# Another order of the first loads, casts and constants, and one reordering per chunk, in a RetNet and HGRN2 layer

**Profiler page.** How to read it: one execution, slowest core, us unless ns; L and a number is a source line. 1 busy time by engine, 2 the same in 40 slices (tenths; PEclk the granted TensorE clock), 3 DMA queues, 4 the chain that set the end, 5 groups by cost and what they waited for, 6 DMA issues and landing times.

```text
span 940.3 us, 18128 instructions; the slowest of 8 cores (936.4 to 940.3 us)
## 1 busy us (share of the span) xinstructions
PE 881.3 (94%) x5986; PEld 522.9 (56%) x5986; DVE 425.9 (45%) x634; ACT 445.7 (47%) x819; POOL 292.6 (31%) x307
## 2 busy tenths in 40 slices
PE   2558999999999999899999999999999999999996
PEld 2226666666676666565446544654456445644762
DVE  3372666767666666521125322541166225721512
ACT  4454877777777765442126411551254124521421
POOL 0020556555644454232005310441045103610220
PEclk9768999999999999899999999999999999999999
DMA  8982299999996007658466984589559955884693
GB/s 254 332 268 66 30 140 115 146 127 132 144 114 121 7 1 251 243 179 291 177 219 223 294 302 175 190 302 308 191 177 309 321 205 191 258 302 168 221 315 124
DMA packets 36989, 186.56 MB, mean 198 GB/s; under 512 B 4514, under 2 KB 6818, under 8 KB 22436
## 3 DMA queue, kind: packets, MB, share of 16 engines
q1 hardware_dynamic: 32020, 166.54, 53.4%
q0 software_dynamic: 4880, 18.88, 17.1%
HBM read 186.45 MB, written 36.70 MB: 237 GB/s over the span
## 4 chain that ended last, share of the span: by engine, by line
PE 73%; DMA 10%; ACT 5%; issue 5%; DVE 5%; POOL 1%; SPq 1%; DVEq 0%; ACTq 0%; POOLq 0%
PE ps L1029 25%; PE ps L1009 24%; PE ps L713 7%; DMA xt<-x 5%; PE ps L905 5%; PE ps L723 4%; DMA wf<-w_in 4%; PE ps L976 1%; DVE rt L1178 1%; PE ps L924 1%; POOL Sr L604 1%; PE ps L719 1%; PE ps L880 1%; PE ps L949 1%; DVE rt L1177 1%
## 5 line engine op out<-in xcount | busy, mean ns | idle before, releaser
L1029 PE MATMUL ps<-wring,aT 128*128 128x512 bf16 x1088 | 240.1, 379 | 0.0
L1009 PE MATMUL ps<-h2T,wring 128*128 128x384 bf16 (+1 forms) x1488 | 233.7, 317 | 0.0
L684 POOL TENSOR_TENSOR aT<-rl 128x384 bf16<-128x384 f32 (+1 forms) x96 | 83.7, 873 | 367.0 <-ACT rl L1686 366.5
L1009 PEld LDWEIGHTS ps<-h2T,wring 128*128 128x128 bf16 x1488 | 144.3, 98 | 81.5
L1029 PEld LDWEIGHTS ps<-wring,aT 128*128 128x128 bf16 x1088 | 106.0, 98 | 125.2
L1686 ACT ACTIVATE rl<-ps 128x384 f32<-128x384 f32 (+1 forms) x192 | 89.5, 471 | 142.5 <-PE ps L1009 138.3
L723 PE MATMUL ps<-win,ogT 128*128 128x512 bf16 x544 | 136.7, 398 | 15.7 <-ACT win L1452 8.2
L713 PE MATMUL ps<-ogT,win 128*128 128x256 bf16 x1024 | 126.0, 279 | 14.4 <-ACT win L1452 6.6
L713 PEld LDWEIGHTS ps<-ogT,win 128*128 128x128 bf16 x1024 | 99.6, 100 | 33.9 <-issue 19.8
L1339 DVE TENSOR_TENSOR aT<-rl 128x384 bf16<-128x384 f32 (+1 forms) x96 | 61.7, 646 | 115.0 <-ACT rl L1686 114.4
L723 PEld LDWEIGHTS ps<-win,ogT 128*128 128x128 bf16 x544 | 51.5, 101 | 79.5 <-issue 29.1
(11 more groups left out here) (153 smaller groups left out, 1109.0 us busy)
## 6 DMA issues: line engine op xcount, KB each, us to landing
wring<-wu_s SPq DMA_DIRECT2D x48, 1024.0 KB, 5.0
wring<-wd_s SPq DMA_DIRECT2D x48, 1024.0 KB, 9.4
wf<-w_in SPq DMA_DIRECT2D x16, 1024.0 KB, 12.0
xt<-x SPq DMA_DIRECT2D x17, 512.0 KB, 19.1
Xb<-x SPq DMA_DIRECT2D x17, 512.0 KB, 10.6
y<-Xb SPq DMA_DIRECT2D x17, 512.0 KB, 9.5
wu_s<-w_up POOLq DMA_DIRECT2D x8, 1024.0 KB, 23.9
wd_s<-w_down POOLq DMA_DIRECT2D x8, 1024.0 KB, 43.6
```

Of the source, the lines that this page charges most:

```text
L684: g.tensor_tensor(out=aT[:, f, 0:n], in0=rl[m % 4][:, 0:n], in1=rl[m % 4][:, 0:n], op=ALU.mult).then_inc(g_aT, 1)
L1009: mm = pe.matmul(ps[bank][:, 0:n], lhsT=wup[w % NR][:, kc, (f % 4) * 128:(f % 4 + 1) * 128], rhs=h2T[:, kc, 0:n], start=kc == 0, stop=kc == 7)
L1029: mm = pe.matmul(ps[2 * l + half], lhsT=aT[:, 4 * q + f, l * 128:(l + 1) * 128], rhs=wdn[w % NR][:, f, half * 512:(half + 1) * 512], start ...
```

**Old kernel.**

| what | value |
|---|---|
| time, median of 3 runs | 943.59 us (941.35 to 1078.98) |
| time of the profiled execution | 941.86 us |
| span of the slowest core in it | 940.3 us (all cores 936.4 to 940.3) |
| TensorE busy | 881.3 us, 94% |
| VectorE, ScalarE, GpSimd busy | 425.9, 445.7, 292.6 us |
| TensorE busy from 0 to 80 us | 3.38, 12.93, 11.61, 12.57 us in four stretches of 20 us |
| TensorE busy from 100 to 340 us | 39.16, 39.06, 38.86, 38.52, 38.74, 39.19 us in six stretches of 40 us |
| moved by DMA from 40 to 60 and from 60 to 80 us | 307 and 205 GB/s |

**Reference program.**

```
x -> h = rmsnorm(x) @ w_in          # 1024 -> 8 column groups of 512
RetNet heads : rotary(q), rotary(k), per-head decay, chunkwise recurrence
HGRN2 heads  : f = lb + (1-lb)*sigmoid(hf);  S_t = diag(f_t) S_{t-1} + (1-f_t) outer i_t
each head    : rmsnorm(o) * silu(gate), then concat @ w_out, residual add
MLP          : relu(rmsnorm(x) @ w_up)^2 @ w_down, residual add, final rmsnorm
outputs      : y of prompt and samples, final states of both kinds
```

**Change tried.** The loads stand in another order: the constants other than `gtab` come after the last piece of w_in, `x` tile 4 before them, `gtab` alone after `x` tile 2, and one more piece of w_in goes ahead of each of `x` tiles 2 and 3. The scan masks (512 KB) are no longer loaded; GpSimd writes them with three memsets. In the beginning VectorE and ScalarE have their casts and their work on tiles 0 and 1 in another order, and the square and scaling of tile 4 are moved into step 2. In every step `values_ret(s)` stands ahead of `gated_hg(j)` on VectorE.

```diff
@@
             load_x_mixer(1)
             for n in range(1, 6):
                 load_win(n)
-            load_consts(((gtab, gtab_d), (masks, masks_d), (scanm, scanm_d), (nwT, nwT_d), (epsr[0:2], epsr_d), (rowm, rowm_d)), d_cst)
             load_cs(0)
-            for n in range(6, 9):
+            for n in range(6, 10):
                 load_win(n)
             load_x_mixer(2)
-            for n in range(9, 12):
+            load_consts(((gtab, gtab_d),), d_gt)
+            for n in range(10, 13):
                 load_win(n)
             load_x_mixer(3)
-            for n in range(12, 16):
+            for n in range(13, 16):
                 load_win(n)
+            load_x_mixer(4)
+            load_consts(((nwT, nwT_d), (masks, masks_d), (epsr[0:2], epsr_d), (rowm, rowm_d)), d_cst)
             load_cs(1)
-            for i in range(4, NT):
+            load_cs(2)
+            for i in range(5, NT):
                 load_x_mixer(i)
                 if i % 2 == 0:
                     load_cs(i // 2)
@@
             g.memset(Sbr, 0.0).then_inc(g_init, 1)
             g.memset(ones, 1.0).then_inc(g_init, 1)
             g.memset(Sbh[1], 0.0).then_inc(g_init, 1)
+
+            g.memset(scanm, 1.0).then_inc(g_scanm, 1)
+            g.wait_ge(g_scanm, 1)
+            g.memset(scanm[:, 0, :].rearrange("p (n t) -> p n t", t=64)[:, :, 0:1], 0.0).then_inc(g_scanm, 1)
+            g.memset(scanm[:, 1, :].rearrange("p (n t) -> p n t", t=8)[:, :, 0:1], 0.0).then_inc(g_scanm, 1)
             def stage(n):
                 if n < 8:
                     g.dma_start(out=wu_s[n].rearrange("p (a k) n -> p a (k n)", a=2), in_=w_up[n, :, :, 0:ROW]).then_inc(d_stu, 16)
@@
                 g.tensor_tensor(out=ogT[:, j, 4:8, :], in0=heads(t1h), in1=heads(rsh),
                                 op=ALU.mult).then_inc(g_ogh, 1)
 
-            g.wait_ge(d_cst, 16 * NCST)
             rotated_q(0)
             rotated_q(1)
             rotated_k(0)
             rotated_k(1)
+            g.wait_ge(d_gt, 16)
+            g.wait_ge(d_cst, 16 * NCST)
             g.wait_ge(v_win, 16 - len(CAST_ACT))
             g.wait_ge(a_win, len(CAST_ACT))
             for s in range(2, 18):
@@
             normed(0)
             cast_win(0)
             normed(1)
-            for n in range(1, 4):
-                cast_win(n)
+            cast_win(1)
+            cast_win(2)
             decay(0)
+            cast_win(3)
             decay(1)
             cast_win(4)
             cast_win(6)
-            v.wait_ge(d_cst, 16 * NCST)
+            v.wait_ge(g_scanm, 3)
             scan(0)
             rotary(0, 0)
+            scan(1)
+            cast_win(8)
             rotary(1, 0)
-            cast_win(8)
-            scan(1)
             kt_qt(0)
             rotary(0, 1)
+            kt_qt(1)
+            cast_win(10)
             rotary(1, 1)
-            cast_win(10)
             normed(2)
-            kt_qt(1)
+            v.wait_ge(d_gt, 16)
             values_ret(0)
+            cast_win(12)
             values_ret(1)
-            cast_win(12)
             normed(3)
             cast_win(14)
-            normed(4)
+            v.wait_ge(d_cst, 16 * NCST)
             for s in range(2, 17):
                 j = s - 2
                 first_half = s % 2 == 0
@@
                 mask_hg(j)
                 state_ret(j)
                 state_hg(j, 0)
+                if s == 2:
+                    normed(4)
                 gated_ret(j)
                 if first_half:
                     scan(s)
@@
                     rotary(s, 0)
                     rotary(s, 1)
                 state_hg(j, 1)
+                values_ret(s)
                 gated_hg(j)
-                values_ret(s)
                 if s + 3 < NT:
                     normed(s + 3)
 
@@
             cast_win(5)
             silu_q(0)
             silu_q(1)
-            cast_win(7)
             a.preload_act_table_set("natural_log_exp_and_others")
             log_f(0)
             log_f(1)
+            cast_win(7)
+            exp_f(0)
             cast_win(9)
-            exp_f(0)
+            exp_f(1)
             square_x(2)
             cast_win(11)
-            exp_f(1)
             square_x(3)
             copy_vph(0)
             copy_vph(1)
             cast_win(13)
             copy_hT(2)
-            square_x(4)
+            cast_win(15)
             a.preload_act_table_set("silu_and_others")
-            cast_win(15)
             silu_g(0)
             silu_g(1)
             copy_hT(3)
@@
                     other(i)
                     other(i + 1)
                 a.preload_act_table_set("natural_log_exp_and_others")
+                if s == 2:
+                    square_x(4)
                 square_ret(j)
                 cast_ret(j)
                 if s % 2 == 0:
```

More of the change, by code:

```diff
@@ L100, in build_nc @@
     masks_d = din("masks", [128, 4, 128], BF16)
-    scanm_d = din("scanm", [128, 2, 512])
     rowm_d = din("rowm", [128, 16])
@@ L262, in build_nc @@
         g_init = sem("g_init")
+        g_scanm = sem("g_scanm")
+        d_gt = sem("d_gt")
         a_ss1 = sem("a_ss1")
@@ L359, in build_nc @@
         v_y = sem("v_y")
-        NCST = 6
+        NCST = 4
         FREE = {5: a_tanh, 4: a_silq, 3: a_gate, 7: a_gateh, 0: v_rotq, 1: v_rotk, 2: v_vp, 6: a_vph}
@@ L1777, in _consts @@
     masks[:, 3, :] = -masks[:, 2, :]
-    scanm = np.ones((128, 2, 512), dtype=f32)
-    scanm[:, 0, ::64] = 0.0
-    scanm[:, 1, ::8] = 0.0
     rowm = np.zeros((128, 16), dtype=f32)
@@ L1791, in _consts @@
         "masks": masks.astype(bf),
-        "scanm": scanm,
         "rowm": rowm,
```

**Estimate beforehand.** Where the change acts first, the kernel was taken to be bound by the loads of w_in and waits put between them. The terms, -10.8 + 2.2 - 3.5, gave about -12 us: 931 us, range 926 to 938 us.

**Effect.** Run time went down by 1.0%.

The changed kernel took 932.56 us (median of 4 runs, 931.65 to 933.5) where the kernel before took 942.47 us in the same comparison: a ratio of 0.9895, 95% interval 0.9879 to 0.9912, or about 9.9 us. One of the four runs of the kernel before was a slow one (1078.98 us), and by the median of the other three (941.35 us) the gain is 8.8 us. The profiled execution took 931.65 us, its slowest core 930.1 us, against 940.3 us before; all cores lie between 924.0 and 930.1 us.

A forecast was written before the change was run, and what follows sets the result against it.

The forecast's parts named there:

- 10.8 us from a last cast that no longer waits: Beginning: the last piece of w_in lands at 63 to 66 us, cast by 69 instead of 79.5: 10.8 us less.
- 2.2 us given back in the first step: Step 2: TensorE's transposes of x tile 4 must wait for its square, moved there: about 2.2 us more.
- 3.5 us from scaling the values ahead of HGRN2's gating: Every second step: TensorE's seven waits of 0.61 us for the scaled values mostly go: 3.5 us less.
- The rival, that the queue's pace holds the last piece until 79 us: Beginning: queue pace, not order, holds w_in's last piece; step 2's stall stays, later gating delays what follows: 947 us.

**Why the prediction was right.**

The time was forecast at 931 us, and 932.56 us was measured: 9.9 us less than the kernel before, where about 12 had been forecast. The main cause is the beginning: the recurrence's first step started 13.45 us earlier (72.48 instead of 85.93 us, mean of the eight cores), and the step itself then took 3.48 us longer; what lies behind that step changed the end by 0.1 us. The sum had three terms, 10.8 us gained at the beginning, 2.2 us given back in the first step and 3.5 us gained in the later steps. Each was off, by 2.7, 1.3 and about 3.5 us, and the errors partly cancelled, so it is in part luck that the time came out so near.

- *10.8 us from a last cast that no longer waits.* Right in mechanism and too small: 13.45 us. Of these, 6.26 us came when the square of x tile 4 was moved out of the way of the last cast alone (the last piece landed no earlier), 3.36 us from the order of the casts alone, and 3.69 us from the order of the loads and the masks made on the chip alone. The forecast named all three, and its landing time for the last piece, 63 to 66 us, held (64.08 us, from 70.65). The last cast was to end at 69 instead of 79.5 us (which makes 10.5 us and not 10.8); as a mean of the cores it ended at 66.72 instead of 78.78 us, and the three projections behind it started 11.84 us earlier. The other 1.61 us the forecast left out, and they come from TensorE's clock: the stretch from the start of these projections to the recurrence's first transposes took 5.29 instead of 6.90 us (means), at a granted clock of 1.00 instead of 0.75. TensorE had stood idle for 4.1 us ahead of these projections before and for 1.2 us after. With the square's move alone it stood 0.2 us there and the clock was 1.00 too; with either of the other two parts alone it stood 5.5 and 3.6 us, and the clock was 0.74 and 0.78.
- *2.2 us given back in the first step.* Right in mechanism, too small: 3.48 us in the whole change, and 3.28 us with the move of the square alone. TensorE stood 2.57 us for the transposes of tile 4, as the forecast had said it would. On the two cores whose clock stayed at its upper level the step took 21.0 us, which is 2.2 us more than the 18.8 us before: the forecast's figure. On the other six the clock fell to its lower level after this wait, and the step took 22.6 to 22.7 us; the next projection took 3.21 us on one of them instead of the 1.89 us of a core where the clock did not fall.
- *3.5 us from scaling the values ahead of HGRN2's gating.* This is the step that failed. With that part alone the kernel took 944.81 us beside 943.88 us, no gain. The seven waits of 0.61 us did go, but the forecast looked only at the wait that ended last and not at the one behind it. In every second step ScalarE squares an odd x tile that SyncE has asked for only in the step before, behind the load of a rotary table that waits for VectorE; the tile takes some 19 to 20 us to land, about the length of a step (18.8 to 19.1 us where nothing waits for x). As soon as the step is shorter, ScalarE waits for the tile and TensorE for ScalarE (a mean of 1.15 us before, 3.4 us in the changed kernel). With the odd tiles asked for earlier these waits are gone, the changed kernel takes 926.64 us, and without the swap it then takes 930.19 us: the swap is worth 3.55 us once the path is free. That this is the figure of the forecast is luck in part. The steps with the waits for the values became 2.25 us shorter in all, most of them by 0.33 us for a wait of 0.61 us, so the size read off the waits was too large as well; the rest lies where no wait for the values went, and part of it goes with a clock that had fallen behind the steps on six of the eight cores of the execution without the swap, and on none with it.
- *The rival, that the queue's pace holds the last piece until 79 us,* did not come about: the queue moved 336 GB/s from 40 to 60 us and had little left after it.

The Trainium skill, page "DMA: Bandwidth & Descriptors", section "Issuing engines are not separate DMA queues", says that loads of the sync and gpsimd engines run on the same 16 engines and interleave. The traces agree: while GpSimd's queue staged the weights (DMA share 1.01 from 100 to 260 us), an x tile of 512 KB took 20.8 us in the median to land (the ten tiles asked for from 100 us on), and the one asked for at 84.5 us, before the staging had begun, 3.4 us.

How a part of the change loses some of its gain in the steps was read from the traces of the parts alone, and was shown by the removal of the waits for x in the changed kernel only. Whether the swap has to do with the lower clock behind the steps stays open.

**What to carry to other kernels.**

Before a wait is counted as a gain, look for the transfer or engine that comes in just behind it: a load that is asked for one step ahead and takes about one step to land caps the step that needs it, and shows little in the waits until the step is made shorter (here 1.15 us in all, and then 3.4 us). Where a ring of buffers feeds the beginning, the order of the casts and of what stands between them is part of the load path, and its parts add up; measure the start of the first steady step for each. Work moved out of the beginning comes back where it lands, and it can cost more than its own time if TensorE waits for it (here 1.85 us of ScalarE's work, and 2.2 to 3.9 us of the step).

**What was not expected of the hardware.**

After the same wait of 2.57 us in the same place, the granted clock of TensorE fell on six cores and not on the other two of one execution. In the four traces that have this wait (2.57 us, on one core 2.72 us) it fell on 22 of the 32 cores. Busy time from 84 to 90 us with the clock (the sixth figure after the stretch's length), core 0 and core 6 of the changed kernel:

```profile
84.00:90.00 6.00, 4.03 (x18) 1.59 (x18) 4.21 (x6) 5.23 (x12) 0.94 (x2) 0.74 0.27 90
```

```profile
84.00:90.00 6.00, 5.20 (x41) 2.78 (x42) 5.07 (x7) 5.82 (x11) 1.86 (x2) 1.00 0.27 87
```

The mean of 0.74 on core 0 mixes the two levels, 1.2 and 2.4 GHz; core 6 stayed at the upper one. The Trainium skill, page "TensorE: Matmul & The Clock Gate", section "HAM oscillation — how this bites in real kernels", says, of a kernel with longer waits than this one, that a wait for data can bring the engine to its lower clock, so that the work behind it starts slow; six cores agree here and two do not. The lower clock cost about 1.6 us of the step (22.6 to 22.7 against 21.0 us). What sets the two cores apart is not known.
